# A float32 transformer kernel: every product as two plain float32 matmuls of 64 stationary columns, in place of three fp32r matmuls on high and low copies

### Which function is being tuned?

```python
# first block
h = rms_norm(x, norm_mix);  u = h @ w_in                       # 1024 -> about 4,900 columns
x = x + merged(gates(h @ w_gate + b_gate), branches) @ w_out
h = rms_norm(x, norm_ffn)
x = x + sum over 2 of 32 experts: (silu(h @ w_eg[e]) * (h @ w_eu[e])) @ w_ed[e]
# second block, i = 0..3
mod = einsum('bd,sde->sbe', silu(c), ada_w[i]) + ada_b[i];  shift, scale, gate = split(mod, 3)
h = x * (1 + scale[0]) + shift[0]
y = mixer_i(h)                                                   # h @ w_in ... @ w_out
x = layer_norm(ALPHA * x + (1 + gate[0]) * y, ln_g[i, 0], ln_b[i, 0])
h = x * (1 + scale[1]) + shift[1]
gu = h @ ffn_w_in[i]                                             # 1024 -> 5632
y = (silu(gu[:, :2816]) * gu[:, 2816:]) @ ffn_w_out[i]           # 2816 -> 1024
x = layer_norm(ALPHA * x + (1 + gate[1]) * y, ln_g[i, 1], ln_b[i, 1])
```

### What does the change do?

`product` becomes two plain float32 matmuls, each with one half (64) of the stationary columns and all of the moving columns, writing the two halves of the output partitions. All high and low copies of weights and activations go, with the ScalarE copies and VectorE subtractions that made them. TensorE takes the weights from their landing slots, and a slot is given back once TensorE has used it. The room of the copies becomes landing slots: 15 of 512 KB instead of 5 in the first block, 11 of 1 MB instead of 4 in the second, 16 instead of 15 in the experts. Float32 matmuls that had 128 stationary columns in one instruction become pairs too; transposes stay.

```diff
-def product(pe, out, a_hi, a_lo, b_hi, b_lo, start, stop):
-    pe.matmul(out, a_hi, b_hi, start=start, stop=False, skip_group_check=True)
-    pe.matmul(out, a_hi, b_lo, start=False, stop=False, skip_group_check=True)
-    return pe.matmul(out, a_lo, b_hi, start=False, stop=stop, skip_group_check=True)
-
-
-def wide(pe, out, a, b, start, stop):
-
-    return pe.matmul(out, a, b, start=start, stop=stop)
-
-
-def narrow(pe, out, a, b, start, stop):
-
-    for part in (slice(0, P // 2), slice(P // 2, P)):
+def product(pe, out, a, b, start, stop):
+
+    step = P // 2
+    for n in range(0, a.shape[-1], step):
+        part = slice(n, min(n + step, a.shape[-1]))
         last = pe.matmul(out[part], a[:, part], b, start=start, stop=stop, skip_group_check=True)
     return last
...
     def send(self, sp, end):
...
             if n >= self.slots:
-                before = n - self.slots
-                if self.pieces[before].plain:
-                    sp.wait_ge(self.used, before + 1)
-                else:
-                    sp.wait_ge(self.split, self.order[before] + 1)
+                sp.wait_ge(self.used, n - self.slots + 1)
...
     def take(self, pe):
 
-        n, p, m = self.taken, self.pieces[self.taken], self.order[self.taken]
+        n, p = self.taken, self.pieces[self.taken]
         self.taken += 1
-        if p.plain:
-            self.wait_landed(pe, n)
-            return p.at(self.raw[n % self.slots])
-        pe.wait_ge(self.split, m + 1)
-        return p.at(self.hi[m % self.held]), p.at(self.lo[m % self.held])
+        pe.wait_ge(self.landed[n % self.slots], self.due[n])
+        return p.at(self.raw[n % self.slots])
...
-                    last = product(pe, ps[:, 4 + 2 * t + c, :], hid_hi[:, b % 2, f, at], hid_lo[:, b % 2, f, at],
-                                   w[0][:, f, cols], w[1][:, f, cols], b == 0 and f == 0,
+                    last = product(pe, ps[:, 4 + 2 * t + c, :], hid[:, b % 2, f, at], w[:, f, cols], b == 0 and f == 0,
                                    b == N_BLOCKS - 1 and f == FT - 1)
...
-        k.second = Stream(nc, "st", second_plan(A), UNIT, k.shared, (0, 1, None, None), (None, None, 0))
...
+                k.second = Stream(nc, "st", second_plan(A), UNIT, [k.shared[0][:, 0:UNIT], k.shared[0][:, UNIT:2 * UNIT]]
+                                  + [None] * 7 + [k.shared[1], k.shared[2]])
```

More of the change, by code:

```diff
@@ L21 @@
 F32 = mybir.dt.float32
-F32R = mybir.dt.float32r
 I32 = mybir.dt.int32
@@ L225, in __init__ @@
             self.pieces += pieces
[L226 to L231, removed]
+        self.raw = list(at)
+        self.landed = [nc.alloc_semaphore(f"{name}_landed{i}") for i in range(self.slots)]
         self.used = nc.alloc_semaphore(name + "_used")
-        self.sent = self.raised = self.lowered = self.taken = 0
-        sums = [0] * slots
+        self.sent = self.taken = 0
+        sums = [0] * self.slots
         self.due = []
         for n, p in enumerate(self.pieces):
-            sums[n % slots] += 16 * len(p.parts)
-            self.due.append(sums[n % slots])
+            sums[n % self.slots] += 16 * len(p.parts)
+            self.due.append(sums[n % self.slots])
     def place(self, ctx, side=None, first=None):
[L242 to L246, removed]
-        return self
-    def wait_landed(self, eng, n):
-        eng.wait_ge(self.landed[n % self.slots], self.due[n])
+        for i, v in enumerate(self.raw[:first]):
+            if v is None:
+                self.raw[i] = ctx.enter_context(self.nc.sbuf_tensor(f"{self.name}_raw{i}", [P, self.unit], F32, side=side))[:]
+        return self
     def send(self, sp, end):
@@ L266, in send, with reach @@
             self.sent += 1
[L268 to L280, removed]
-            if p.plain:
[L282 to L297, removed]
+    def reach(self, used):
+        return max(self.sent, min(used + self.slots, len(self.pieces)))
     def take(self, pe):
-        n, p, m = self.taken, self.pieces[self.taken], self.order[self.taken]
+        n, p = self.taken, self.pieces[self.taken]
         self.taken += 1
-        if p.plain:
-            self.wait_landed(pe, n)
-            return p.at(self.raw[n % self.slots])
-        pe.wait_ge(self.split, m + 1)
-        return p.at(self.hi[m % self.held]), p.at(self.lo[m % self.held])
+        pe.wait_ge(self.landed[n % self.slots], self.due[n])
+        return p.at(self.raw[n % self.slots])
 def columns(w, KT, n0, n1, step=4):
@@ L409, in pe @@
                     continue
-                wh, wl = S.take(pe)
+                w = S.take(pe)
                 if name in self.narrow:
@@ L438, in wait_filled, with draining @@
             eng.wait_ge(self.S.used, self.chunks[c][1])
[L440 to L447, removed]
-        yield self.close
[L449 to L460, removed]
+    def draining(self, eng, drain):
+        for c in range(1, len(self.chunks)):
+            yield self.marks[self.chunks[c][0]]
+            drain(eng, c - 1)
+        yield self.close
+        drain(eng, len(self.chunks) - 1)
 FT, HID = 2, 2816
@@ L526, in _ @@
                 extra["sp", 0](sp)
[L527 to L530, removed]
+            for n, at in enumerate(range(S.sent, S.reach(end))):
+                if between and n in between:
+                    between[n](sp)
+                S.send(sp, at + 1)
             if also:
@@ L668, in _ @@
         def _(sp):
-            S.send(sp, S.slots)
+            S.send(sp, S.slots - 2)
         @block.tensor
@@ L679, in _ @@
                     at = k.last_perm[:, t * P:(t + 1) * P]
-                    pe.matmul(out, at, k.last_hi[:, cols], start=True, stop=False, skip_group_check=True)
-                    last = pe.matmul(out, at, k.last_lo[:, cols], start=False, stop=True, skip_group_check=True)
+                    last = product(pe, out, at, k.last_y[:, cols], True, True)
             last.then_inc(k.scattered, 1)
@@ L773, in open_chunk @@
     depth = S.pieces[S.taken].depth
-    wh, wl = S.take(pe)
+    w = S.take(pe)
     for t in range(2):
         for kt in range(depth):
-            last = product(pe, k.ps[:, t, :], k.h_hi[:, kt, t * P:(t + 1) * P], k.h_lo[:, kt, t * P:(t + 1) * P],
-                           wh[:, kt, :], wl[:, kt, :], kt == 0, False)
+            last = product(pe, k.ps[:, t, :], k.h[:, kt, t * P:(t + 1) * P], w[:, kt, :], kt == 0, False)
     last.then_inc(S.used, 1)
@@ L1009, in _ @@
                 for c in range(2):
-                    last = pe.matmul(ps[:, row_banks[c], :], k.ones[:], gate[1][:, c * BANK:(c + 1) * BANK], start=True, stop=True)
+                    last = product(pe, ps[:, row_banks[c], :], k.ones[:], gate[1][:, c * BANK:(c + 1) * BANK], True, True)
                 last.then_inc(row_summed, 1)
@@ L1054, in column_sums @@
                 for i in range(16):
-                    op = narrow(pe, ps[:, bank, i:i + 1], ada[:, s, i * P:(i + 1) * P], k.ones[:, 0:1], True, True)
+                    op = product(pe, ps[:, bank, i:i + 1], ada[:, s, i * P:(i + 1) * P], k.ones[:, 0:1], True, True)
                     if i == 15:
@@ L1061, in next_gate @@
             def next_gate(bank, c):
-                pe.matmul(ps[:, bank, :], k.ones[:], slot[0][:, c * BANK:(c + 1) * BANK], start=True, stop=True
-                          ).then_inc(ada_rows, 1)
+                product(pe, ps[:, bank, :], k.ones[:], slot[0][:, c * BANK:(c + 1) * BANK], True, True).then_inc(ada_rows, 1)
             for kind, b, a in order[:-2]:
@@ L1419, in gather @@
     for i in (2 * c, 2 * c + 1):
-        for w in range(2):
-            for t in range(2):
-                last = pe.matmul(out[:, i % 2 * 256:(i % 2 + 1) * 256], (M.h_hi, M.h_lo)[w][:, t, i * P:(i + 1) * P],
-                                 perm[:, t].rearrange("p x s -> p (x s)"), start=w == t == 0, stop=w == t == 1,
-                                 skip_group_check=True)
+        for t in range(2):
+            last = product(pe, out[:, i % 2 * 256:(i % 2 + 1) * 256], M.h[:, t, i * P:(i + 1) * P],
+                           perm[:, t].rearrange("p x s -> p (x s)"), t == 0, t == 1)
     return last
@@ L1765, in program @@
                     at = i % 2 * 256 + t * P
-                    for w, h in enumerate((M.h_hi, M.h_lo)):
-                        last = pe.matmul(ps[:, i // 2, at:at + P], h[:, t, i * P:(i + 1) * P].bitcast(F32), k.ident[:],
-                                         start=w == 0, stop=w == 1, skip_group_check=True)
+                    last = product(pe, ps[:, i // 2, at:at + P], M.h[:, t, i * P:(i + 1) * P], k.ident[:], True, True)
             last.then_inc(rows_turned, 1)
@@ L1918, in scatter @@
                     at = M.permT[p // 2 % 2][:, p % 2, t * P:(t + 1) * P]
-                    pe.matmul(out, at, y_hi[:, cols], start=True, stop=False, skip_group_check=True)
-                    pe.matmul(out, at, y_lo[:, cols], start=False, stop=True, skip_group_check=True).then_inc(spread, 1)
```

(122 more changed lines are left out.)

401 lines of the change are left out of this document (124 added, 277 removed).

### What did one profiled run look like?

The page is one execution under the profiler, slowest core; times in us unless marked ns, Lnnn a source line. Parts: engine busy times, 40 slices in busy tenths (PEclk is TensorE's granted clock), DMA queues, the critical chain, the costliest instruction groups (busy, mean ns, idle before and its releaser), DMA issues. The chain is left out here.

```text
span 2221.9 us, 31078 instructions
## 1 busy us (share of the span) xinstructions
PE 2083.8 (94%) x12561; PEld 1578.9 (71%) x12561; DVE 1382.3 (62%) x1953; ACT 825.5 (37%) x1077; POOL 140.2 (6%) x239
## 2 busy tenths in 40 slices
PE   7999988899998888999999899999979999999997
PEld 7887767644433333787888878888867887887886
DVE  6897677511111111567887778877978887768445
ACT  4353244311111110444333554444643443554442
POOL 2000100000000000000111001110000111000000
PEclk9999988999999999999999999999999999999999
DMA  8845543799999999546997449985445995535651
GB/s 296 287 135 181 185 159 108 303 396 420 420 421 420 421 420 420 192 152 198 380 355 241 134 134 347 352 304 162 136 139 173 370 349 198 160 116 193 199 183 64
DMA packets 288529, 567.87 MB, mean 256 GB/s; under 512 B 68352, under 2 KB 181504, under 8 KB 263808
## 3 DMA queue, kind: packets, MB, share of 16 engines
q1 hardware_dynamic: 267392, 490.31, 61.9%
q0 software_dynamic: 20992, 75.54, 9.2%
HBM read 564.71 MB, written 1.05 MB: 255 GB/s over the span
## 5 line engine op out<-in xcount | busy, mean ns | idle before, releaser
L324 PE MATMUL ps<-st_hi,sb_h_hi 128*128 128x512 f32 (+1 forms) x728 | 272.9, 375 | 10.2 <-DVE sb_h_lo L1202 4.6
L326 PE MATMUL ps<-st_hi,sb_h_lo 128*128 128x512 f32 (+1 forms) x728 | 265.0, 364 | 0.0
L325 PE MATMUL ps<-st_lo,sb_h_hi 128*128 128x512 f32 (+1 forms) x728 | 264.6, 363 | 0.0
L1882 PE MATMUL ps<-es_raw,moe_hg 128*64 128x512 f32 x904 | 225.1, 604 | 12.4 <-DMA es_raw<-in_w_expert_gate_dram 9.2
L324 PE MATMUL ps<-ring_hi,sb_h_hi 128*128 128x512 f32 (+1 forms) x504 | 191.2, 379 | 3.6 <-DVE sb_h_lo L847 2.1
L326 PE MATMUL ps<-ring_hi,sb_h_lo 128*128 128x512 f32 (+1 forms) x504 | 188.0, 373 | 0.0
L325 PE MATMUL ps<-ring_lo,sb_h_hi 128*128 128x512 f32 (+1 forms) x504 | 187.8, 373 | 0.0
L296 DVE TENSOR_TENSOR st_lo<-ring_raw,st_hi 128x2048 fp32r<-128x2048 f32 (+1 forms) x66 | 148.9, 2256 | 41.8 <-ACT st_hi L286 41.7
L296 DVE TENSOR_TENSOR st_lo<-st_raw,st_hi 128x2048 fp32r<-128x2048 f32 x64 | 146.4, 2288 | 30.3 <-ACT st_hi L286 30.3
L324 PEld LDWEIGHTS ps<-st_hi,sb_h_hi 128*128 128x128 f32 x728 | 139.2, 191 | 35.4 <-issue 10.0
L1882 PEld LDWEIGHTS ps<-es_raw,moe_hg 128*64 128x64 f32 x904 | 70.4, 138 | 125.3 <-issue 123.6
(11 more groups left out here) (764 smaller groups left out, 4167.0 us busy)
## 6 DMA issues: line engine op xcount, KB each, us to landing
t_aw<-in_ada_w_dram POOLq DMA_DIRECT2D x144, 512.0 KB, 6.5
es_raw<-in_w_expert_up_dram SPq DMA_DIRECT2D x58, 1024.0 KB, 26.5
es_raw<-in_w_expert_gate_dram SPq DMA_DIRECT2D x55, 1024.0 KB, 26.1
es_raw<-in_w_expert_down_dram SPq DMA_DIRECT2D x55, 1024.0 KB, 26.7
st_raw<-in_ffn_w_in_dram SPq DMA_DIRECT2D x90, 512.0 KB, 5.9
ring_raw<-in_ffn_w_in_dram SPq DMA_DIRECT2D x86, 512.0 KB, 6.1
ring_raw<-in_ffn_w_out_dram SPq DMA_DIRECT2D x23, 1024.0 KB, 7.3
st_raw<-in_ffn_w_out_dram SPq DMA_DIRECT2D x21, 1024.0 KB, 7.8
```

The lines of the kernel that those rows point to most:

```text
L324: pe.matmul(out, a_hi, b_hi, start=start, stop=False, skip_group_check=True)
L325: pe.matmul(out, a_hi, b_lo, start=False, stop=False, skip_group_check=True)
L326: return pe.matmul(out, a_lo, b_hi, start=False, stop=stop, skip_group_check=True)
L1882: last = pe.matmul(ps[h * SL:(h + 1) * SL, bank, :], M.hg[p // 2 % 2][:, kt, at:at + SL], w[h][:, kt - a, :], start=kt == 0, stop=kt == 7, ...
```

### What were the times without the change?

| | before |
|---|---|
| time, median of 3 | 2227.72 us |
| times of the 3 executions | 2221.84, 2227.72, 2228.92 us |
| span of the profiled execution | 2221.9 us |
| PE busy | 2083.8 us (94%), 12561 matmuls |
| DVE busy | 1382.3 us (62%) |
| ACT busy | 825.5 us (37%) |
| moved by DMA | 567.87 MB, mean 256 GB/s |
| of it by the queue of GpSimd (`ada_w`) | 75.54 MB |
| products of three matmuls, moving operand of 512 columns, second block | 728 + 504 + 328 + 24 |
| the same, first block | 80 + 80 |
| products of three matmuls, moving operand mostly of 256 columns | 144 + 104 + 96 + 56 |

### What was expected?

Outside the experts the kernel was taken to be bound by TensorE. 2228 - 520 (products) + 140 (feed-forward DMA) + 25 (mixer chains) gave about 1870 us, between 1780 and 1970.

### What happened to the run time?

Change in run time: +11.7%.

The changed kernel takes 2482.74 us (median of 4, 2481.01 to 2484.48) against 2224.78 us for the kernel before in the same measurement. The ratio is 1.1175, with a 95% interval of 1.1151 to 1.12: it is 258 us slower. The profiled execution has a span of 2482.7 us.

The account below looks back on a forecast made before the run.

Parts of the forecast that it names:

- two plain matmuls of 64 stationary columns and 512 moving ones start every 0.43 us: Experts of the kernel before: 16 matmuls in 3.65 us, read as this price; so each 512-wide product saves 0.27 us.
- Halves run side by side: Experts: the two matmuls of a pair overlap; the change writes the same pairs with one moving operand.
- The other side: Products: halves sharing one moving operand don't overlap, 0.86 us instead of 0.70, kernel about 2500 us; chance of slower 0.04.
- The number of products: 512-wide products: 1584 in second block, 160 in first, saving about 470 us; 400 narrower ones about 50 more.
- The DMA's limit in the feed-forward stages: Feed-forward stages: loads take 171 us at about 350 GB/s, products 114 us; three stages give back about 140 us.
- Chains in the mixers: Mixers: chains of small steps, partly hidden behind products, should surface with 20 to 30 us.
- Copies, waits and slots: VectorE and ScalarE: the splits vanish but were mostly hidden; no separate saving given.

### Why was the prediction wrong?

**What set the outcome.** A product became dearer on TensorE, the engine that sets the time. Three fp32r matmuls on the high and low parts take 0.688 us for 128 by 128 by 512; plain float32 takes 0.860 us, both measured by themselves. With 256 moving columns it is 0.366 and 0.436 us. The kernel has 1536 products of the first size (1312 in the second block, 224 in the first) and 656 of the second (464 and 192), all three matmuls before: 1536 * 0.172 + 656 * 0.070 = 310 us.

The traces bear this out. The busy times of groups overlap and can't be added, so each record is counted here only up to the start of the next. In this count the matmuls outside the experts with 256 to 512 moving columns rose from 1389 to 1688 us, by 299. The gather and the scatter of the experts, two fp32r matmuls before and plain float32 now, rose from 34.7 to 56.2 and from 37.8 to 58.7 us, by 42. The experts' own matmuls, plain in both kernels, fell by 12, and the small ones rose by 6. Together, before rounding, that makes TensorE's 336 us.

Cheaper matmuls in the same places settle it: with three bf16 matmuls (0.68 us) for a product in the second block, and everything else as changed, the kernel took 2194.6 us, 1.1% less than before instead of 12% more. (That block then computes something else; its loads, waits and slots are those of the changed kernel.)

**The step that failed: "two plain matmuls of 64 stationary columns and 512 moving ones start every 0.43 us".** The prediction took 16 rows of matmuls in 3.65 us, in the experts of the kernel before, for 16 instructions, so 8 pairs. They were 8 instructions: one call of `down` runs through 2 slices, 2 column halves and 2 experts, and a plain float32 matmul leaves two records. A pair therefore took 0.86 us: the two weight loads seen every 0.43 us were one of each half, and each half needs two. In the kernel that runs each form by itself, records of two halves start 0.43 us apart by twos, and those of one half alone start 0.43 us apart one by one. So each product of 512 columns cost 0.17 us more where the prediction had it save 0.27, and where 520 us of TensorE's time were to go, 336 came. The trace before had the proof: the helper `narrow`, which already worked in halves, makes 3 stages * 2 * 16 * 2 halves = 192 matmuls for the column sums of `ada_w`, and its group says x384.

```profile
L337 PE MATMUL ps<-ones,t_ada 128*64 128x1 f32 x384 | 13.7, 199 | 0.4
```

The fp32r groups have one record to an instruction, which hid it.

**Halves run side by side.** The prediction said that two halves on different output partitions overlap, and this was right. A half of 64 columns alone takes 0.861 us, two halves together 0.860 us. But that only brings the split back to the price of the whole instruction (0.864 us), and that is 3.8 times what two bf16 halves cost (0.227 us). It isn't a discount on the whole product.

**The other side.** The prediction's strongest way to slower put 0.86 us on a product and 2500 us on the kernel; the price and nearly the time came true. Its reason, halves that share a moving operand not overlapping, did not: with two moving operands a pair takes 0.858 us. The chance of slower was given as 0.04, and it took only a count of program calls against records to see that 0.86 was the price already paid in the experts.

**The number of products.** The prediction had 1744 products of 512 columns and 400 narrower ones. 272 of the second block's, in groups marked "+1 forms", have 256 moving columns, and the first block has 224 of 512, not 160, so the count by form is 1312 + 224 and 656. This mattered little: at the prediction's own saving of 0.27 us, and half of it for the narrower ones, the right counts give about 500 us saved instead of 520.

**The DMA's limit in the feed-forward stages.** The prediction let the loads, 171 us a stage at 350 GB/s, outlast the products. This was not reached, since products now take longer than the loads: in the first feed-forward stage the share of the DMA fell from 0.98 to 0.81. With products of two bf16 matmuls (about 0.45 us) in the second block the mechanism did appear: in one execution of 1977 us TensorE waited 58 us for feed-forward weights, at 383 to 386 GB/s, where the prediction had about 140 us for three stages. The term was right in kind and too large.

**Chains in the mixers.** The prediction let 20 to 30 us of them surface. TensorE's waits for `X` and `df_U`, made by VectorE, show that in the changed kernel they did not: 4.4 and 4.0 us in the kernel before, 4.4 and 0.2 after. With two bf16 matmuls they took 9.9 and 7.5 us. What they cost in all was not measured.

**Copies, waits and slots.** The prediction called the splits on VectorE and ScalarE mostly hidden, and this was right. The change took 1065 us of work off VectorE and ScalarE, while TensorE's idle time fell by only 75 us, of which some belongs to the experts: there the wait for weights (11.8 and 7.0 us before, by the chief releasers) is nearly gone. No cost of the later release of landing slots was found: with three bf16 matmuls a product and the new slots, the second block took 1265 us against 1317 before.

### What carries over to other kernels?

Before a price is read from a profile, count the program's calls of that instruction against the profile's records: here plain float32 had two records to an instruction and fp32r one, and the factor of two turned a loss of 12% into a forecast gain of 16%. A plain float32 product costs 1.25 times three fp32r ones, so in time, splitting into high and low parts pays as long as the other engines hide it. And work taken off engines that aren't the bottleneck returns little: 1065 us of it went here, and TensorE's idle time fell by 75.

### What was not expected of the hardware?

- A plain float32 matmul leaves two records in the trace and an fp32r one leaves one: 32 whole products gave 64 records, 96 fp32r matmuls 96.
- A plain float32 matmul with 64 stationary columns takes as long as one with 128 (0.861 and 0.864 us at 512 moving columns). Two of 64, or four of 32, on different output partitions run side by side in that time.
- With few moving columns the split does pay: the 64 products on `hg_QF` with 64 moving columns were 14.8 us busy whole and 8.3 us as halves; the column sums with one moving column 24.0 and 12.6 us.
- bf16 matmuls on the high halves of float32 words, read with a stride of 4 bytes, ran at (274.18 - 267.15) / 32 = 0.22 us a product, about as on bf16 words (31 records of each were 7.19 and 7.07 us busy). In the full kernel such matmuls started 0.226 us apart.
